# Three-block layer stack: first product-key queries taken from the unnormed stream, keys loaded earlier, last four picks' values turned

**Profiler page.** One profiled execution on the slowest core, in us unless ns is written; L12 is line 12 of the kernel. 1 busy time (PEld: TensorE's weight loads), 2 busy tenths in 40 slices (PEclk: granted clock), 3 DMA queues, 4 the chain that ended last, 5 costly groups with the idle time before them and its releaser, 6 DMA issues.

```text
span 2550.8 us, 41793 instructions
## 1 busy us (share of the span) xinstructions
PE 2346.9 (92%) x15831; PEld 1529.0 (60%) x15832; DVE 1299.6 (51%) x3184; ACT 973.7 (38%) x2128; POOL 287.0 (11%) x283
## 2 busy tenths in 40 slices
PE   7999989999999999999999999998788777899998
PEld 5679955555555555555477798552222322398997
DVE  2678632222222222222256667776666665567785
ACT  3454321222211111111144455554344444456774
POOL 0000000000000000000000002444444444100000
PEclk9999999999999999999999999999999999999999
DMA  7758799999999999999967557999999999833553
GB/s 299 291 218 318 291 409 416 428 428 428 428 428 429 428 400 376 429 429 428 421 227 313 209 206 291 420 421 421 421 422 421 421 421 422 350 136 138 178 185 133
DMA packets 94202, 885.08 MB, mean 347 GB/s; under 512 B 10480, under 2 KB 10480, under 8 KB 11376
## 3 DMA queue, kind: packets, MB, share of 16 engines
q1 hardware_dynamic: 54144, 594.57, 57.6%
q0 software_dynamic: 39920, 288.65, 27.4%
HBM read 882.13 MB, written 1.05 MB: 346 GB/s over the span
## 4 chain that ended last, share of the span: by engine, by line
PE 58%; DMA 30%; DVE 5%; ACT 4%; issue 2%; POOL 1%; SPq 0%; ACTq 0%; DVEq 0%; POOLq 0%
PE psum L896 16%; DMA weight_ring<-in_moe_pairs 14%; DMA work<-in_uv,work 13%; PE psum L1193 10%; PE psum L1205 7%; PE psum L1652 7%; PE psum L1746 2%; DMA weight_ring<-in_stream 2%; PE psum L919 2%; PE psum L1147 2%; PE psum L1168 1%; ACT work L3126 1%; PE psum L745 1%; DVE work L2758 1%; DMA work<-in_moe_pairs 1%
## 5 line engine op out<-in xcount | busy, mean ns | idle before, releaser
L1652 PE MATMUL psum<-work 128*128 128x512 f32 x1024 | 499.9, 621 | 114.5 <-ACT work L3618 114.4
L1652 PEld LDWEIGHTS psum<-work 128*128 128x128 f32 x1024 | 180.6, 192 | 424.6 <-ACT work L3618 274.9
L2758 DVE CUSTOM_DVE_ANT_0 work<-work 128x1024 f32<-128x1024 f32 x256 | 313.4, 1224 | 212.6 <-DMA work<-in_uv,work 212.2
L2386 DVE TENSOR_TENSOR work<-psum,work 128x256 f32<-128x256 f32 x132 | 56.1, 425 | 676.4 <-PE psum L1179 676.4
L1193 PE MATMUL psum<-work 128*64 128x256 f32 x3168 | 365.2, 383 | 22.0 <-DMA work<-in_moe_pairs 17.3
L1962 DVE TENSOR_TENSOR ring_parts<-weight_ring,peer_parts 128x1024 fp32r<-128x1024 f32 x226 | 270.5, 1221 | 133.8 <-ACT peer_parts L3194 109.3
L3818 POOL DMA_INDIRECT work<-in_uv,work x256 | 274.5, 1072 | 377.1 <-PE psum L1652 340.2
L1193 PEld LDWEIGHTS psum<-work 128*64 128x64 f32 x3168 | 224.8, 137 | 153.1 <-issue 41.2
L3194 ACT ACTIVATE peer_parts<-weight_ring 128x1024 fp32r<-128x1024 f32 x225 | 231.3, 1053 | 217.2 <-DMA weight_ring<-in_stream 123.0
L1205 PE MATMUL psum<-weight_ring,work 128*64 128x512 f32 x1056 | 244.2, 599 | 15.4 <-DMA weight_ring<-in_moe_pairs 9.3
L3356 ACT ACTIVATE work<-psum 128x256 f32<-128x256 f32 x132 | 50.5, 383 | 331.2 <-PE psum L1193 331.2
(11 more groups left out here) (384 smaller groups left out, 3172.9 us busy)
## 6 DMA issues: line engine op xcount, KB each, us to landing
work<-in_moe_pairs SPq DMA_DIRECT2D x96, 2048.0 KB, 23.4
weight_ring<-in_stream SPq DMA_DIRECT2D x182, 1024.0 KB, 5.0
weight_ring<-in_moe_pairs SPq DMA_DIRECT2D x64, 2048.0 KB, 23.8
chunkbuf<-in_moe_pairs SPq DMA_DIRECT2D x32, 2048.0 KB, 22.4
work<-in_by_vector POOLq DMA_DIRECT2D x12, 1024.0 KB, 8.8
work<-in_uv,work POOLq DMA_INDIRECT x256, 22.6
work<-in_rows POOLq DMA_DIRECT2D x1, 1248.0 KB, 14.0
xT<-in_x POOLq DMA_DIRECT2D x1, 1024.0 KB, 12.2
```

What stands on the lines that cost most here:

```text
L1652: mm = pe.matmul(psum[:, 2 * t + h, :], m["diag"][:, g % DIAGS, :], m["rows_of_uv"][row_place[g]][:, D + h * 512:D + (h + 1) * 512], start ...
L2386: ve.tensor_tensor(tb, psum[:, 6, 0:256].rearrange("p (q k) -> p q k", q=4), m["b_gu"][:, slice(b0, b0 + 4) if q is None else bass.ds(b0, ...
L2758: ve.tensor_tensor_reduce(row, row, m["h_nat"][:, t, :], 1.0, 0.0, ALU.mult, ALU.add, m["score"][:, g:g + 1]).then_inc(pick_s, 1)
```

**Old kernel.**

| what | value |
|---|---|
| time, median of 3 | 2551.24 us |
| profiled execution: its time is one of the three runs (2548.47 to 2552.76), its span | 2550.8 us |
| TensorE busy | 2346.9 us (92%) |
| VectorE busy | 1299.6 us (51%) |
| ScalarE busy | 973.7 us (38%) |
| gathers | 256, 22.6 us from issue to landing (median) |
| all DMA | 885.08 MB, mean 347 GB/s |
| DMA rate between 1780 and 2180 us | 421 to 422 GB/s |

**Task.**

```python
x = x + gate_m * mixer_out                       # residual ahead of it
h = modulate(rmsnorm(x, g_ffn), shift, scale)
q = (h @ w_q).reshape(n, 8, 2, 128)              # 8 heads, two halves
s = einsum('nhpd,phkd->nhpk', q, sub_keys)       # 128 keys a half
s1, i1 = top_k(s[:, :, 0], 16)
s2, i2 = top_k(s[:, :, 1], 16)
top_s, pos = top_k((s1[..., :, None] + s2[..., None, :]).reshape(n, 8, 256), 16)
experts = take_along_axis((i1[..., :, None] * 128 + i2[..., None, :]).reshape(n, 8, 256), pos, -1)
gate = softmax(top_s)
a = gelu(einsum('nd,nhkd->nhk', h, u_tab[experts]))
x = x + gate_f * einsum('nhk,nhkd->nd', gate * a, v_tab[experts])
```

**Patch.**

- The queries of head 0 are formed from x times the gain (not yet divided by the root mean square), chunk by chunk right behind the output projection. The shift enters as two extra columns; the root and the shift are applied to the result, tile by tile, and each tile is scored on its own.
- ScalarE makes the raw high halves and the squares in the residual; VectorE makes the raw low halves and sums the squares. The norm takes one product in place of eight.
- h itself, its rows and its halves are made after the first search has started; heads 1 and 2 get their queries at picks 2 and 5, the others at 12, 22, 31, 40 and 49. The first picks are scored between these steps and the second search.
- The keys get a place of their own and are loaded after `ho` (in the recurrence) in place of after the residual. The memory places of the row buffers shift.
- The last four picks of the second tile are computed as v transposed times the diagonal, straight into channels by tokens; the sum of the picks before them is copied out behind pick 252's turn and added turned.

```diff
+QUERIES_AT = {1: 2, 2: 5, 3: 12, 4: 22, 5: 31, 6: 40, 7: 49}
 # TensorE
+    for c in range(DC):                      # raw_queries
+        ...
+        if c == 6:
+            mean_of_sum("f2", E, bank("ms:f2", MEAN_AT), m["sq"][:, 0, :])
+        pe.wait_ge(*at(f"raw_high:{c}"))
+        product(w_high, m["raw_high"], c, T + 2)
+        pe.wait_ge(*at(f"raw_low:{c}"))
+        mm = product(w_high, m["raw_low"], c, T)
+        ...
+        mm = product(w_low, m["raw_high"], c, T + 2)
+def values_added_turned():
+    for c in range(DC):
+        ...
+        pe.matmul(place_of_channels(c, 1), m["y_nat"][:, 1, c * P:(c + 1) * P], ident[:, :], start=False, ...)
+def turned_values_of(g):
+    ...
+    pe.wait_ge(pick_d, g + 1)
+    for c in range(DC):
+        at0 = D + c * P
+        mm = pe.matmul(place_of_channels(c, 1), m["rows_of_uv"][row_place[g]][:, at0:at0 + P],
+                       m["diag"][:, g % DIAGS, :], ...)
-queries(0)
-turned_rows_of_h(0)
+raw_queries()
 pe.wait_ge(keys_in, 16)
-keyed(0, 5)
-for i in range(1, 4):
+unread("f2", E, 3, 6)
+for t in range(TT):
+    keyed_first(t)
+unread("h_f2", E, 12, 6)
+for i in range(4):
     turned_rows_of_h(i)
-for i in (1, 2):
-    queries(i)
-    keyed(i, 5 + 2 * (i % 2))
 for g in range(PICKS):
-    if g in (2, 14, 26, 38, 50):
-        queries(3 + g // 12)
-    if g in (4, 16, 28, 40, 52):
-        keyed(3 + g // 12, 5 + 2 * ((3 + g // 12) % 2))
+    for i, at_pick in QUERIES_AT.items():
+        if g == at_pick:
+            queries(i)
+        if g == at_pick + (1 if i < 3 else 2):
+            keyed(i, 5 + 2 * (i % 2))
+    if g >= PICKS - TURNED:
+        turned_values_of(g)
+        if g == PICKS - TURNED + 1:
+            values_added_turned()
+        continue
     values_of(g)
-turned_values(1)
 # VectorE
+first_queries()
 searched_first()
+gated(0)
+scored(0)
+parts_of_f2()
+scored(1)
+lows(FRONT + 25, 2)
+scored(2)
+scored(3)
+lows(FRONT + 26, 2)
 searched(1, first_beside)
 # GpSimd
-gp.wait_ge(*at("x_mixed2"))
+gp.wait_ge(*at("ho"))
 gp.dma_start(m["keys"].rearrange("p j k -> p (j k)"), dram["keys"]).then_inc(keys_in, 16)
```

More of the change, by code:

```diff
@@ L67 @@
 DIAGS = 4
-WHOLE_BY_VECTOR = (2, 4, 6)
+TURNED = 4
+RAW_AT, MEAN_AT = 0, 7
+QUERIES_AT = {1: 2, 2: 5, 3: 12, 4: 22, 5: 31, 6: 40, 7: 49}
+HIGHS_AT = {3: 6, 4: 15, 5: 24, 6: 33, 7: 42}
+LOWS_AT = {3: 9, 4: 18, 5: 27, 6: 36, 7: 45}
 BY_VECTOR = 12
@@ L638, in plan @@
                 m["hg_stat"] = small[:, 208:232]
+                keys_at = 32768 - 4 * T - SLOT
+                assert a.at <= keys_at + SLOT
+                a.at = keys_at + SLOT
                 m["hoT"] = a.take(4, T)
@@ L667, in plan @@
                 m["diag"] = a.take(DIAGS, P)
+                rows_at = keys_at - (EARLY - 2) * SLOT
+                assert a.at <= rows_at
+                a.at = keys_at + SLOT
                 m["expert"] = a.take(PICKS).bitcast(U32)
                 m["sums"], m["shares"] = a.take(UNITS), a.take(UNITS)
[L670 to L673, removed]
+                late.append(keys_at)
+                m["keys"] = work[:, keys_at:keys_at + SLOT].rearrange("p (j k) -> p j k", j=16)
                 early = [rows_at + k * SLOT for k in range(EARLY - 2)] + [0, SLOT]
@@ L676, in plan @@
                 m["y_nat"] = hT[:, :, :].rearrange("p (t a) n -> p t (a n)", t=TT)
+                wide = DC * (T + 2)
+                m["raw_high"] = work_head[:, m["scratch"]:m["scratch"] + wide].rearrange("p (c n) -> p c n", c=DC)
+                m["raw_low"] = work_head[:, m["scratch"] + wide:m["scratch"] + wide + DC * T] \
+                    .rearrange("p (c n) -> p c n", c=DC)
+                m["query_bias"] = m["shares"][:, 0:2]
             if stage == 3:
@@ L1621, in peer, with raw_queries, product @@
                 m, E = A[2], sig[2, "ffn", "tensor"]
-                mean_square("f2", E, m["sq"], DC)
-                unread("f2", E, 10, 7)
+                def raw_queries():
+                    ps = [bank(f"raw_q:{j}", RAW_AT + j) for j in range(2)]
+                    k, begun = split[2].k("peer_q"), set()
+                    def product(w, x, c, n):
+                        for j in range(2):
+                            at0 = c % 4 * 256 + j * P
+                            mm = pe.matmul(ps[j][:, 0:n], w[:, at0:at0 + P], x[:, c, 0:n], start=(j not in begun),
+                                           stop=True, skip_group_check=True)
+                            begun.add(j)
+                        return mm
+                    for c in range(DC):
+                        q = split[2].turn_of(k, c // 4)
+                        w_high, w_low = high_halves[:, q % HIGHS, :], split[2].at(ring_parts, q)
+                        if c % 4 == 0:
+                            pe.wait_ge(split[2].low, q + 1)
+                        if c == 6:
[4 more added lines that the diff above has]
+                        mm = product(w_high, m["raw_low"], c, T)
+                        if c % 4 == 3:
+                            mm.then_inc(split[2].read, 1)
+                        mm = product(w_low, m["raw_high"], c, T + 2)
+                    mm.then_inc(*used.up("raw_q"))
                 def turned_rows_of_h(i):
@@ L1629, in turned_rows_of_h @@
                         t, c = i // 2, 4 * (i % 2) + j
+                        if i < 2:
+                            pe.wait_ge(*at(f"h:f2:{c}"))
                         mm = pe.transpose(ps[:, j * P:(j + 1) * P], hT[:, c, t * P:(t + 1) * P], ident[:, :])
@@ L1633, in queries @@
                 def queries(i):
-                    columns_of_parts(2, "peer_q", i, h_high, m["h_low"], None if i else "f2", 4 + 2 * (i % 2))
+                    if i == 1:
+                        pe.wait_ge(*at("parts:f2:7"))
+                    columns_of_parts(2, "peer_q", i, h_high, m["h_low"], None, 4 + 2 * (i % 2))
                 def keyed(i, b):
@@ L1645, in keyed, with keyed_first @@
                     mm.then_inc(*E.up(f"ps:{i}"))
+                def keyed_first(t):
+                    ps = bank(f"ps:0:{t}", 5 - t)
+                    pe.wait_ge(*at(f"pq_sb:0:{t}"))
+                    for j in range(2):
+                        mm = pe.matmul(ps[:, j * P:(j + 1) * P], m["pqT"][:, j, t * P:(t + 1) * P], m["keys"][:, j, :],
+                                       start=(j == 0), stop=True, skip_group_check=True)
+                    mm.then_inc(*E.up(f"ps:0:{t}"))
                 def values_of(g):
@@ L1655, in values_of, with place_of_channels @@
                     mm.then_inc(pick_v, 1)
+                def place_of_channels(c, t):
+                    return psum[:, 4 + c // 2, c % 2 * T + t * P:c % 2 * T + (t + 1) * P]
                 def turned_values(t):
@@ L1668, in peer @@
-                turned_rows_of_h(0)
-                pe.wait_ge(keys_in, 16)
-                keyed(0, 5)
-                for i in range(1, 4):
+                def values_added_turned():
+                    for c in range(DC):
+                        if c % 4 == 0:
+                            pe.wait_ge(*at(f"y_nat:1:{c // 4}"))
+                        pe.matmul(place_of_channels(c, 1), m["y_nat"][:, 1, c * P:(c + 1) * P], ident[:, :], start=False,
+                                  stop=True, skip_group_check=True)
@@ new lines, in turned_values_of @@
+                def turned_values_of(g):
+                    if g == PICKS - TURNED:
+                        pe.wait_ge(*at("x_out2:tile0"))
+                    pe.wait_ge(pick_d, g + 1)
+                    for c in range(DC):
+                        at0 = D + c * P
+                        mm = pe.matmul(place_of_channels(c, 1), m["rows_of_uv"][row_place[g]][:, at0:at0 + P],
+                                       m["diag"][:, g % DIAGS, :], start=(g == PICKS - TURNED and c % 2 == 0), stop=True,
+                                       skip_group_check=True)
+                        if g == PICKS - 1 and c % 2:
+                            mm.then_inc(*E.up(f"y_turned:1:{c // 2}"))
+                    if g < PICKS - 1:
+                        mm.then_inc(pick_v, 1)
@@ L1994, in scaled_parts @@
                 ve.wait_ge(*at(f"rs:{tag}"))
-                if tag == "f2":
-                    ve.wait_ge(*at("gains:mod2"))
                 for c in range(DC + 2):
@@ L2001, in scaled_parts @@
                         tt(V, sq[:, c, :], src[:, c, :], m["rs"], ALU.mult, f"scaled:{tag}:{c}")
[L2002 to L2005, removed]
                     if c >= 2:
-                        if tag == "f2" and c - 2 in WHOLE_BY_VECTOR:
-                            ve.wait_ge(*at(f"h:{tag}:{c - 2}"))
                         low_parts(tag, V, hT, h_high, low, c - 2, f"high:{tag}")
@@ L2156, in masks, with raw_low, residual_raw @@
                     ve.tensor_copy(masks_16[s], m["r"]["mask"]).then_inc(*masks_set.up(f"mask{s}"))
+            def raw_low(V, m, c):
+                ve.wait_ge(*at(f"raw_high:{c}"))
```

(129 more changed lines are left out.)

9 lines of the change are left out of this document (1 added, 8 removed).

**Outcome.** The kernel needs nearly the same time, 0.37% more.

The changed kernel took 2559.05 us (median of 6 runs, 2557.52 to 2566.19) beside 2552.0 us for the kernel before: ratio 1.0037, 95% interval 1.0026 to 1.0047. It is slower, by 7 us in the medians. The forecast was 2547.4 us.

The account below looks back on a forecast made before the run. The prediction took the second block's last part to be bound by 256 gathers of 1 MB at about 421 GB/s. Its terms, -6.5 + 2.5 + 1.0 - 0.8 = -3.8 us, gave 2547.4 us, range 2542.5 to 2553.0.

Parts of the forecast that it names:

- the first gather leave 6.5 us sooner: Front of the second block's last part: head 0's query products start right behind the output projection, gaining 6.5 us.
- 2.5 us for a weight piece: After the first search: a 1 MB weight piece, formerly loaded before the gathers, falls among them and gives back 2.5 us.
- 1 us of idle DMA: Among the picks: query products of heads 1 and 2 hold back gathers waiting for buffers, costing an estimated 1 us.
- its rival: Early picks release buffers late, DMA idles some 9 us more, ending at about 2556 us; chance of slower 0.12.
- The likely case: Whole change: the start's gain less its losses, plus the end's gain, sums to -3.8 us, so 2547.4 us.
- 0.8 us for the turned picks: End of the gathers: 1.1 us of copies and transposes go, eight turned products cost about 2.3 us; about 0.8 us left.

**Why the prediction was wrong.**

The prediction had the first gather leave 6.5 us sooner; it left 6.7 us sooner. That step held: queries taken from the unnormed stream need 8.4 us from the last residual chunk to the first search, in place of 15.1.

It then gave back 2.5 us for a weight piece that would be pushed in among the gathers. That term was nil. The piece still went ahead of them: at 1559.2 to 1562.9 us before (3.7 us at 283 GB/s), at 1553.6 to 1557.1 us after (3.5 us at 304 GB/s), both 1.05 to 1.06 MB. Up to the first gather's data the kernel before moved 3.16 MB (18.68 us at 169 GB/s), the changed one 2.11 MB (12.00 us at 176); the difference is the keys' 1.05 MB and nothing else.

The step that failed is the estimate of 1 us of idle DMA for the query products of heads 1 and 2, which now stand between the picks. It measured 16 us: behind the first gather the changed kernel loses 17.3 us against full DMA rate, the kernel before 1.0 us. That is the main cause of the measured outcome: 16.3 us lost, less the 6.7 us of the start and 1.6 us for 0.7 MB fewer bytes, are the 8 us by which the last gather is late (660.4 us behind the last residual chunk in place of 652.3).

The mechanism was in the text of the prediction as its rival, early picks that release their buffers late, with a price of 9 us more idle time and 2556 us; that price was too low as well. The likely case gave its 1 us without a sum: it named the query products of the two heads, and not the waits of VectorE that come with them. The chain that held the gathers up to gather 16, and with it about 12.7 of the 17.3 us, has four links (picks and gathers are counted from 0, and gather g + 8 waits for the buffer of pick g), partly beside each other, and the queue holds only eight gathers of 2.49 us, 20 us in all: head 1's 48 query products ahead of pick 2 (5.7 us), VectorE's wait for head 1's key scores with pick 4's score behind it (5.4 us), head 2's products ahead of pick 5 (5.7 us), and VectorE's wait for head 1's softmax, made behind pick 7, with pick 8's score behind it (6.8 us). From gather 8 to gather 20 the kernel before needs 28.7 us, about what twelve gathers take at 2.49 us each; the changed one needs 51.7 us. The last 4.6 us were lost a little later, where head 3's products (6.1 us) stand ahead of pick 12 and gather 20 leaves 7.4 us behind gather 19 (28 us at 351 GB/s). With heads 1 and 2 put back ahead of pick 0 the same block, with the same gap, ran at 420 GB/s, and the kernel before has a gap of 7.3 us at its head 3 and stayed at 421. So this part of the loss needs the empty queue that the four links left behind them; no run moved head 3 alone.

The runs show that it is the chain and neither part alone. With 14 in place of 48 products for each of the two heads and the same order, the last gather left 8.4 us sooner (ratio to the kernel before 1.0012, from 1.0037). With all products and only the two waits taken out, by making the softmax behind pick 5 and the scores of picks 4 to 7 ahead of the second search, it left 7.7 us sooner (ratio 1.0003). Each of the two took away about half of the loss (9.0 and 9.6 us of idle DMA were left of 17.3); no run did both. With the old order, both heads ahead of pick 0 behind the new start, nothing was won (1.0052): pick 0's buffer then comes free 21 us later, since h is now made behind the first search. From the order of the steps I take it that the early start did not shorten the work ahead of gather 16; it moved h, its rows and its halves, which had stood ahead of the first gather, to behind it. The Trainium skill says under "Perfetto Trace Analysis", section "Identifying Performance Opportunities", to look for the gaps on the engine that should be saturated and for the semaphore that ends them; here that reading, done on the DMA engines between 1576 and 1616 us, leads from the late gathers to TensorE's query products and to VectorE's two waits for ScalarE.

At the end the prediction had 0.8 us for the turned picks. The residual came 1.9 us sooner behind the last gather: eight turned products took 1.9 to 2.0 us and not 2.3, and the residual now starts while the last of them still run. 0.6 us of it was lost at once: the weight half (1.05 us) that ScalarE makes ahead of the squares ran beside the turning before and now starts together with the residual, so the squares start 0.99 us behind it in place of 0.38. With the old tail put back the kernel ended 354.2 us behind the last gather, with the turned one 352.9: worth 1.3 us. Against the kernel before (353.1) only 0.2 us are left, because block three's mean product now starts behind the last residual chunk and not ahead of it, 1.2 us. From the code I put this down to the PSUM banks, which are handed out in turn: the product of the norm ahead of the first queries took the next bank in turn before and takes a fixed one now, so every later bank is shifted by one. That is not shown: no run put the turn back.

TensorE's granted clock was 0.50, its 1.2 GHz level, from 1560 to 1576 us, after two stretches of 4 us in which it was busy for 3.4 and 1.9 us (windows of the changed kernel):

```profile
1552.00:1556.00 4.00, 3.42 (x29) 3.10 (x28) 2.85 (x12) 0.83 (x3) 0.00 (x0) 1.00 0.58 190
1556.00:1560.00 4.00, 1.90 (x18) 1.74 (x16) 3.66 (x18) 0.83 (x2) 1.92 (x2) 1.00 0.56 168
```

Before the change it was 1.00 from 1560 to 1576 us, and 0.92 and 0.66 in the next two stretches. Picks 0 and 1 took 5.8 us of TensorE in place of 5.2. This can carry some tenths of a microsecond of the outcome; it is not the main cause, as the clock was as low in the two runs that lost about half as much, with fewer products and with the two waits taken out. "TensorE: Matmul & The Clock Gate", section "What's actually happening", of the Trainium skill has 1.2 GHz as the level of an idle TensorE; the trace agrees on that level, with its 0.50.

**What to carry to other kernels.**

Where a stream of gathers sets the pace, what counts is not when the first one leaves but whether buffers come free at the stream's rate from then on. Before an early start is bought by moving work behind it, write down for each of the next two rounds of buffers what must happen before its release, on every engine, and compare that with the depth of the queue (here 8 times 2.49 us). A queue that has run empty also exposes the next block, which a full one would have covered. And anchor two traces at the last common event: the chunk used here stood at 1539.6 to 1548.2 us in these runs, a spread as large as the effect.

**What the runs showed of the hardware.**

- The gathers ran at 421 GB/s on this one core, with eight buffers of 1 MB, eleven from pick 64 on. "DMA: Bandwidth & Descriptors" of the Trainium skill, section "Where 436 GB/s comes from", says that the HBM side binds transfers between HBM and SBUF at about 358 GB/s, and also names 425 GB/s as measured with 16 MB. The trace lies near the second figure and above the first; the measurement decides, and it is 421.
- A product of a 128x128 weight with 128 moving columns in float32 took 0.23 us in a long row (16 products, 32 records, 3.74 us), and 0.28 us in a short one (4 products, 8 records, 1.13 us); as v transposed times the diagonal, a pick cost 1.9 to 2.0 us, the same as its two products of 512 columns (1.98 us).
